# Recurrent chunks in four interleaved streams, each on two banks of partial sums, in place of two streams on four banks each

## What was changed

There are four streams (a to d), each 2 stages behind the one before, and each takes 2 of the 8 tiles in place of 4. Each has one buffer of two banks (Z) in place of four banks. The products of the levels lie in its upper halves, which the turned inputs held before them, and the scores and maps in its lower halves. TensorE therefore waits for the three ScalarE copies of the turned inputs before the scores, and for VectorE's masks of the scores before two groups of level 0. The share of the output that comes from inside the chunk is copied out by VectorE in two instructions, where ScalarE did it in one. The additions of the maps and of the output are merged: one instruction of 128 elements for two of 64. The last product of the output is a 19th stage of its own (K_Y), behind the one that carries the state. The products of the maps are issued in another order, which alternates the two chunks. No arithmetic is added or taken away.

```diff
-        for x in "ab":
+        for x in "abcd":
...
-                "S": [pb("S0"), pb("S1")], "X": pb("X"), "DD": pb("DD"),
+                "Z": ctx.enter_context(nc.psum_tensor(f"k{p}{x}_Z", [P, 2, BANK], F32)),
...
-        K_LV, K_W, K_MAPS, K_STATE, K_OUT = range(3 + 2 * LEVELS, 8 + 2 * LEVELS)
-        STAGES = K_OUT + 1
+        K_LV, K_W, K_MAPS, K_STATE, K_OUT, K_Y = range(3 + 2 * LEVELS, 9 + 2 * LEVELS)
+        STAGES = K_Y + 1
+        WAYS = 4
+
+        LOW, HIGH = slice(2 * P, 3 * P), slice(3 * P, 4 * P)
...
+        def part(Z, bank, half, c, hh):
+
+            return Z[rows(c), bank, half.start + hh * CH:half.start + (hh + 1) * CH]
+
-        PER = NT // 2
+        PER = NT // WAYS
 
         def schedule(stage_of):
 
-            for step in range(PER * STAGES + LAG):
-                for x in range(2):
+            for step in range(PER * STAGES + LAG * (WAYS - 1)):
+                for x in range(WAYS):
                     at = step - LAG * x
                     if 0 <= at < PER * STAGES:
                         n, k = at // STAGES, at % STAGES
-                        stage_of(streams[x], streams[x]["q"], n, 2 * n + x, k)
+                        stage_of(streams[x], streams[x]["q"], n, WAYS * n + x, k)
...
                 if k == 0:
 
                     if n:
-                        pe.wait_ge(q["in_out"], n)
+                        pe.wait_ge(q["y_out"], n)
...
                 elif k == 1:
 
-                    if n:
-
-                        pe.wait_ge(chain["state_added"], 2 * t - 1)
-                        pe.wait_ge(q["y_out"], n)
+                    pe.wait_ge(q["turned_out"], n + 1)
...
                         if l == 0:
-                            pe.wait_ge(q["turned_out"], n + 1)
+                            pe.wait_ge(q["rest_masked"], 2 * n + 1)
...
+                        if l == 0:
+                            pe.wait_ge(q["rest_masked"], 2 * n + 2)
...
                 elif k == K_MAPS:
                     pe.wait_ge(q["w_out"], n + 1)
-                    for c in range(2):
-                        half, bank = rows(c), B["S"][c]
-                        for hh in range(2):
-                            nc.tensor.matmul(bank[rows(hh), 0:CH], WZ[half, hh, 0, :], sc[half, hh, 1, :], start=True, stop=True)
...
-                        last.then_inc(q["q_done"], 1)
-                    for hh, c in tiles:
-                        o = B["X"][rows(c), 2 * P + hh * CH:2 * P + (hh + 1) * CH]
...
+                    for hh in range(2):
+                        for held, streamed, first in ((sc[:, hh, 1, :], WZ[:, hh, 1, :], True), (sc[:, hh, 3, :], tk[:, hh, V, :], False)):
+                            for c in range(2):
+                                nc.tensor.matmul(part(B["Z"], c, LOW, c, hh), held[rows(c)], streamed[rows(c)],
+                                                 start=first, stop=not first)
+
+                    def maps(at, held, streamed, start=True, stop=True):
+                        for hh, c in tiles:
+                            last = nc.tensor.matmul(B["Z"][rows(hh), c, at * CH:(at + 1) * CH], held[rows(c), hh, :],
+                                                    streamed[rows(c), hh, :], start=start, stop=stop)
+                        return last
+
+                    W, Zs = WZ[:, :, 0, :], WZ[:, :, 1, :]
+                    maps(0, W, sc[:, :, 1, :])
+                    maps(1, W, tk[:, :, BE, :])
+                    maps(2, tk[:, :, BE, :], Zs, stop=False)
+                    last = maps(2, tk[:, :, KE, :], tk[:, :, V, :], start=False)
+                    last.then_inc(q["q_done"], 1)
                 elif k == K_STATE:
-                    pe.wait_ge(q["q_out"], 2 * n + 1)
+                    pe.wait_ge(q["q_out"], n + 1)
                     pe.wait_ge(chain["state_added"], 2 * t + 1)
                     step(B, t, 0)
-                else:
-                    pe.wait_ge(q["q_out"], 2 * n + 2)
+                elif k == K_OUT:
                     pe.wait_ge(chain["state_added"], 2 * t + 2)
                     if 2 * t + 1 < NCH - 1:
                         step(B, t, 1)
-                        pe.wait_ge(q["h_added"], 2 * n + 2)
-                    for hh, c in tiles:
+                else:
+                    if 2 * t + 1 < NCH - 1:
+                        pe.wait_ge(chain["state_added"], 2 * t + 3)
+                    for c in range(2):
+                        for hh in range(2):
...
-                elif k == K_MAPS:
-                    act.wait_ge(q["in_done"], n + 1)
-                    nc.scalar.activation(F["y"][:, t, :, :], pair(B["X"][:, 2 * P:3 * P]), ACT.Copy).then_inc(q["in_out"], 1)
...
                 elif k == K_MAPS:
+                    dve.wait_ge(q["q_done"], n + 1)
+                    nc.vector.tensor_tensor(pair(F["qt"][:, t, :]), Z[:, :, 0:CH], pair(F["ar"][:, 1, t * P:(t + 1) * P]), ALU.add)
+                    nc.vector.tensor_copy(F["g"][:, t, :, :], Z[:, :, CH:2 * CH])
                     for c in range(2):
-                        half = slice(t * P + c * CH, t * P + (c + 1) * CH)
-                        dve.wait_ge(q["q_done"], 2 * n + c + 1)
-                        nc.vector.tensor_tensor(F["qt"][:, t, rows(c)], B["S"][c][:, 0:CH], F["ar"][:, 1, half], ALU.add)
-                        nc.vector.tensor_copy(F["g"][:, t, c, :], B["S"][c][:, CH:2 * CH]).then_inc(q["q_out"], 1)
+                        last = nc.vector.tensor_copy(F["y"][rows(c), t, :, :], pair(Z[rows(c), c, LOW]))
+                    last.then_inc(q["q_out"], 1)
...
-                    dve.wait_ge(q["in_out"], n + 1)
+                elif k == K_Y:
                     dve.wait_ge(q["y_done"], n + 1)
-                    for hh in range(2):
-                        last = nc.vector.tensor_tensor(F["y"][:, t, hh, :], B["S"][hh][:, 3 * CH:4 * CH], F["y"][:, t, hh, :],
-                                                       ALU.add)
-                    last.then_inc(q["y_out"], 1)
+                    nc.vector.tensor_tensor(F["y"][:, t, :, :], Z[:, :, 3 * CH:4 * CH], F["y"][:, t, :, :], ALU.add
+                                            ).then_inc(q["y_out"], 1)
```

More of the change, by code:

```diff
@@ L1942, in chunks_phase @@
         names = ("turned turned_out scored masked rest_masked levels d_first d_turned p_done p_out d_done d_ready dt_done dt_ready "
-                 "lv_done lv_out w_done w_out q_done q_out h_added in_done in_out y_done y_out link").split()
-        chain = sems(nc, ctx, " ".join(["state_done state_added"] + [f"{x}_{n}" for x in "ab" for n in names]), f"k{p}_")
+                 "lv_done lv_out w_done w_out q_done q_out h_added y_done y_out link").split()
+        chain = sems(nc, ctx, " ".join(["state_done state_added"] + [f"{x}_{n}" for x in "abcd" for n in names]), f"k{p}_")
         streams = []
-        for x in "ab":
+        for x in "abcd":
             sb = lambda n, s, dt=F32: ctx.enter_context(nc.sbuf_tensor(f"k{p}{x}_{n}", s, dt))
-            pb = lambda n: ctx.enter_context(nc.psum_tensor(f"k{p}{x}_{n}", [P, BANK], F32))
             streams.append({
@@ L1981, in step @@
                 for hh in range(2):
-                    last = nc.tensor.matmul(B["DD"][rows(hh), P + c * CH:P + (c + 1) * CH], F["g"][rows(hh), t, c, :],
+                    last = nc.tensor.matmul(B["Z"][rows(hh), 1 - c, 3 * P:3 * P + CH], F["g"][rows(hh), t, c, :],
                                             ST[rows(hh), 2 * t + c, :], start=True, stop=True)
@@ L1992, in stage @@
                     if n:
-                        pe.wait_ge(q["in_out"], n)
+                        pe.wait_ge(q["y_out"], n)
                     for j, src in enumerate((F["be"][:, tok], F["ke"][:, tok], F["v"][:, tok], F["ar"][:, 0, tok])):
-                        last = nc.tensor.transpose(B["X"][:, j * P:(j + 1) * P], src, T["ident"][:, :])
+                        last = nc.tensor.transpose(B["Z"][:, j // 2, (2 + j % 2) * P:(3 + j % 2) * P], src, T["ident"][:, :])
                     last.then_inc(q["turned"], 1)
                 elif k == 1:
-                    if n:
-                        pe.wait_ge(chain["state_added"], 2 * t - 1)
-                        pe.wait_ge(q["y_out"], n)
+                    pe.wait_ge(q["turned_out"], n + 1)
                     for w, held in enumerate((F["bt"], F["kt"])):
@@ L2005, in stage @@
                             for hh in range(2):
-                                last = nc.tensor.matmul(B["S"][hh][rows(c), w * P:(w + 1) * P], held[rows(hh), chunk(c)],
+                                last = nc.tensor.matmul(B["Z"][rows(c), hh, w * P:(w + 1) * P], held[rows(hh), chunk(c)],
                                                         F["ar"][rows(hh), :, chunk(c)], start=True, stop=True)
@@ L2012, in stage @@
                     for hh, c in tiles:
-                        last = nc.tensor.matmul(B["DD"][rows(c), rows(hh)], Dt[rows(c), hh, :], R["ident2"][rows(c), :],
```

(47 more changed lines are left out.)

7 lines of the change are left out of this document (2 added, 5 removed).

## The program it belongs to

```python
def hybrid_layer(x, ...):
    xn = rmsnorm(x, ln1_g)
    proj = xn @ w_in
    r, k, v, q, kc, vc, ks, vs, kw, vw, gl = jnp.split(proj, cuts, axis=-1)
    y_rw = rwkv7_mix(xn, r, k, v, ...)        # the part that the change touches
    y_nsa = nsa_mix(q, kc, vc, ks, vs, kw, vw, gl, ...)
    x = x + jnp.concatenate([y_rw, y_nsa], axis=-1) @ w_out
    x = x + moe_ffn(rmsnorm(x, ln2_g), ...)
    return x
```

## Where the time went without the edit

| what | value |
|---|---|
| median of 3 runs | 3148.46 us (3148.11 to 3157.32) |
| profiled execution, own time | 3151.38 us |
| its span | 3149.6 us |
| PE busy | 2813.5 us, 89% |
| PEld busy | 2306.5 us, 73% |
| DVE busy | 1498.5 us, 48% |
| ACT busy | 672.4 us, 21% |
| POOL busy | 297.9 us, 9% |
| mean granted TensorE clock | 0.946 |

### Profiler output for the unedited kernel

How to read it: one execution, slowest core, us unless ns; L and a number is a source line. 1 busy time by engine, 2 the same in 40 slices (tenths; PEclk the granted TensorE clock), 3 DMA queues, 4 the chain that set the end, 5 groups by cost and what they waited for, 6 DMA issues and landing times. The chain is left out here.

```text
span 3149.6 us, 66420 instructions
## 1 busy us (share of the span) xinstructions
PE 2813.5 (89%) x26577; PEld 2306.5 (73%) x26578; DVE 1498.5 (48%) x4074; ACT 672.4 (21%) x1457; POOL 297.9 (9%) x473
## 2 busy tenths in 40 slices
PE   6977999888888888895899998999999999999995
PEld 4545545347474747455899998989999999999984
DVE  3424777145757565244455554444444444434321
ACT  2213665122222222121111111111111011101100
POOL 0000000001010101112101110110101101001001
PEclk9987999999998989896999999999999999999997
DMA  5000000100000000715999998998999898878631
GB/s 180 0 3 13 1 1 1 33 21 3 21 3 21 12 11 3 279 54 163 298 337 343 339 337 273 323 289 287 301 292 310 270 294 272 288 245 263 211 107 33
DMA packets 390153, 514.58 MB, mean 163 GB/s; under 512 B 20680, under 2 KB 300904, under 8 KB 389992
## 3 DMA queue, kind: packets, MB, share of 16 engines
q1 hardware_dynamic: 368984, 440.39, 42.3%
q0 software_dynamic: 19568, 67.15, 8.4%
q10 hardware_dynamic: 1440, 4.74, 0.4%
HBM read 471.57 MB, written 40.67 MB: 163 GB/s over the span
## 5 line engine op out<-in xcount | busy, mean ns | idle before, releaser
L531 PE MATMUL x_PU<-x_hT,w 128*64 128x112 f32 (+6 forms) x10496 | 985.9, 279 | 49.5 <-issue 48.4
L531 PEld LDWEIGHTS x_PU<-x_hT,w 128*128 128x128 f32 (+1 forms) x10496 | 971.7, 169 | 64.6 <-issue 55.7
L579 PE MATMUL x_PY<-x_act_T,x_w 128*64 128x112 f32 (+7 forms) x4816 | 508.3, 279 | 0.0
L579 PEld LDWEIGHTS x_PY<-x_act_T,x_w 128*128 128x128 f32 (+1 forms) x4816 | 489.4, 175 | 7.5 <-issue 3.0
L663 ACT ACTIVATE x_sig<-x_glu 128x256 f32<-128x256 f32 x256 | 106.7, 417 | 1314.8 <-DVE x_glu L691 1314.8
L691 DVE TENSOR_SCALAR x_glu<-x_PU,x_bias 128x256 f32<-128x256 f32 x256 | 123.9, 484 | 496.5 <-PE x_PU L531 496.5
L708 DVE TENSOR_SCALAR x_yT<-x_PY,x_bias 128x256 f32<-128x256 f32 x256 | 112.1, 480 | 366.0 <-PE x_PY L579 366.0
L762 POOL DMA_INDIRECT out_rows<-x_ysb,x_idx_out x59 | 95.3, 1615 | 1346.9 <-DVE x_ysb L720 1123.7
L1810 PE MATMUL f_PX<-xnT,f_W 128*128 128x512 f32 x384 | 169.1, 599 | 7.1 <-DMA f_W<-in_w_in 7.0
L1810 PEld LDWEIGHTS f_PX<-xnT,f_W 128*128 128x128 f32 x384 | 73.5, 193 | 99.8 <-issue 93.3
L958 PE MATMUL p_PP<-w_nsa,xnT 128*128 128x512 f32 (+1 forms) x384 | 141.7, 529 | 3.0 <-ACT gates L999 1.5
(11 more groups left out here) (833 smaller groups left out, 3624.2 us busy)
## 6 DMA issues: line engine op xcount, KB each, us to landing
w<-in_moe_w SPq DMA_DIRECT2D x256, 1024.0 KB, 8.5
x_w<-in_moe_w SPq DMA_DIRECT2D x64, 2048.0 KB, 7.8
f_W<-in_w_in SPq DMA_DIRECT2D x12, 512.0 KB
w_nsa<-in_w_in SPq DMA_DIRECT2D x8, 652.0 KB, 14.1
yT<-in_x SPq DMA_DIRECT2D x8, 512.0 KB, 6.5
yT<-in_nsa_cmp_w SPq DMA_DIRECT2D x2, 2048.0 KB, 12.2
wout<-in_w_out SPq DMA_DIRECT2D x8, 512.0 KB, 13.3
x<-in_x ACTq DMA_DIRECT2D x8, 512.0 KB
```

What stands on the lines that cost most here:

```text
L531: last = nc.tensor.matmul(PU[rows, c % 4, side, 0:N], w1[c // 2][:, k, side, cols], hT[:, k, 0:N], start=(k == 0), stop=(k == DC - 1))
L579: last = nc.tensor.matmul(PY[rows, pair % 2, c % 2, 0:N], w2[c // 4][:, k, cols], act_T[:, k, 0:N], start=(k == 0), stop=(k == FC - 1))
```

## Expected

It took round trips between PE, ACT and DVE, with no engine full, to bound the four phases. Levels (6.4 us less) and the rest (13.6 us less) gave 20 us a phase, 80 us in all: 3070 us, range 3046 to 3106 us.

## Measured

The kernel now needs 1.6% less time.

With the change the kernel took 3100.28 us (median of 4 runs, 3097.49 to 3102.84) against 3148.28 us before: a ratio of 0.984, 95% interval 0.9829 to 0.9852. It is faster by 48 us, where 78 us was predicted for the likeliest case.

What follows compares the result with a forecast made beforehand.

Steps and rivals of the forecast that it cites:

- the likeliest case: Whole kernel: 3070 us predicted, range 3046 to 3106 us, with a chance of 0.93 of being faster.
- The limit: Four phases: no engine full (DVE 47.7 of 89 us); two streams await each other's round trips, four should fill the gaps.
- The levels: In each phase: 20 levels, 35.4 us, become 10 of about 2.9 us, 29 us in all, 6.4 us less.
- The rest and the ramps: Each phase outside the levels: 53.6 us becomes 40 us, longer ramps, added stage and new waits included, 13.6 us less.
- VectorE's load: In a phase of 69 us: DVE's work stays near 48 us, with its own waits nearly as full as PE.
- Nothing else changes: Outside the four phases of about 89 us each, 356 us in all, nothing of the kernel is touched.
- The other side: Phases: one late stream holds up three; 44 steps of 2.1 us make 92 us, kernel 3162 us; slower 0.03.
- The sum: Levels 6.4 us and rest 13.6 us less: 20 us for a phase, 80 us for four.

## Review

### Why the prediction was right on the direction and on the mechanism, and 30 us too high on the gain

**The limit.** The prediction said that no engine was full in the four recurrent phases, that the two streams of tiles waited for each other's round trips between TensorE, ScalarE and VectorE, and that four tiles in flight would fill the gaps. That is the main cause of the measured 48 us. The pace went from 10.9 to 8.6 us a tile, which is 8 x 2.3 = 18.4 us in each of the four phases, or 74 us. With the changed code cut back to two streams, everything else of the change kept, the kernel took 3229.9 us, 2.6% more than before. So merging the instructions, repacking the banks, reordering the maps and giving the output's last product its own stage earned nothing without the extra streams.

How much they earn with them is open. The prediction put the new order of the products of the maps at nothing, and it takes 0.9 us of TensorE's time from each tile: the same 48 instructions took 2.0 us before and take 1.1 us after, in the two-stream run too. In the four-stream kernel TensorE goes on to the next group without a wait there, so up to 0.9 of the 2.3 us a tile (an estimate from these rows; at most 29 of the 74 us) can come from the order. No run has four streams and the old order.

**The levels.** It priced a level of four tiles at 2.76 us of TensorE's own issue, 2.9 us with waits. With all four streams in levels the trace shows 2.67 us. The price was right and the assumption behind it was not: the streams stand 2 stages apart, so for much of the time one of them is at its first or last stages while the others are in levels, and then one level took 4.16 us. On average over a tile, whose 19 stages took 34.4 us, two stages took 3.6 us. The levels were not a block of their own to which a rate could be given.

**The rest and the ramps: the step that failed.** It took 40 us for everything outside the levels, ramps included, and so 69 us for a phase of 89 us, a gain of 20 us. (From the first transpose to the last addition a phase took 92.0 us before; the 89 us leave out its ends, so the gains are what can be compared.) A phase got 14.6 us shorter, 92.0 to 77.4 us on average. The better pace is worth 18.4 us, so a gain of 20 us held next to no room for filling and emptying four streams, which takes 8.8 us of a phase where it took 4.8 us before. That is 4 us for each phase and 16 us in all. An experiment confirms that the ramps cost this much: with the streams 1 stage apart in place of 2, the steady pace stayed (34.1 against 34.4 us for four tiles), the ramps fell to 5.5 us, and the kernel took 3083.1 us, 17 us less.

**VectorE's load.** It called VectorE, with its waits on its own results, nearly as full as TensorE. VectorE was busy for 50 of 77 us, TensorE for 65. When 3.6 us of VectorE's work in each phase was moved to ScalarE, the pace and the kernel's time did not move (3100.0 against 3100.3 us). What holds the steady pace at 8.6 us a tile, where TensorE's own issue at 29 ns would be about 6.4 us (220 instructions; an estimate from the rate in the levels), is therefore not VectorE's total. With the streams 3 stages apart the pace got better, to 8.1 us a tile. That distance mixes the two halves of a level, in which the streams ask for different engines; but so does a distance of 1 stage, where the pace stayed at 8.5 us and TensorE waited 7.3 us of a phase for the carried state. Whether the streams' asking for one engine at the same time is a part of the limit is therefore not shown. The waits of one stream in a queue whose order is fixed were seen in the trace and not isolated.

**Nothing else changes: wrong by 7 us.** The prediction summed the four phases alone. The three stretches between them, whose code is the same, grew from 61.6, 61.8 and 61.6 us to 65.1, 63.5 and 63.6 us. TensorE has less to do in the last microseconds of a phase, when three of the four streams are finished, and the granted clock then stands at 0.50 for 6 to 10 us of the next stretch, where it was low for about 4 us before. It falls again later in the stretch; over a whole stretch it was low for about 7 us before, each time, and for about 17, 11 and 11 us after (estimates from mean granted clocks of 0.94, and of 0.87, 0.91 and 0.91). The features' own products show it, for TensorE in the first of these stretches (busy us, mean ns of one). Before:

```profile
L1784 PE MATMUL f_PX<-rw_hwa,rw_w2a 64*128 64x512 f32 x4 | 3.4, 1010 | 0.0
L1780 PE MATMUL f_PX<-rw_blockones,rw_bonus 128*128 128x2 f32 x16 | 1.9, 251 | 1.5 <-PEq L36 1.5
```

After:

```profile
L1784 PE MATMUL f_PX<-rw_hwa,rw_w2a 64*128 64x512 f32 x4 | 3.8, 1094 | 0.0
L1780 PE MATMUL f_PX<-rw_blockones,rw_bonus 128*128 128x2 f32 x16 | 3.5, 352 | 1.7 <-PEq L36 1.7
```

When products without use were added in the tail of each phase, the time at half clock in a stretch fell back to about 7 us, and the stretch, from TensorE's first product in it, to 60.0 to 60.7 us, as before the change (60.5 to 60.7 us), from 62.2 to 63.8 us. So this give-back is shown to be the clock's. That it starts in the tail is borne out in two of the three stretches; behind the third phase the clock was low for 6.7 of the first 16 us all the same, and the time was saved later in the stretch. The Trainium skill, page "TensorE: Matmul & The Clock Gate", section "HAM oscillation — how this bites in real kernels", describes a TensorE that waits between bursts and so begins the next burst at half rate. The traces here agree: with two streams in the changed code, 4 us with TensorE busy for 2.14 us were followed by 10 us at a granted clock of 0.52.

**The other side.** The strongest way to a slower kernel was that waits for the shared banks stretch each of the 44 steps to 2.1 us. A step took 34.4 / 19 = 1.8 us. The waits exist: the state's product waits up to 1.1 us at a time for the copies that share its banks. The Trainium skill, page "PSUM — Partial Sum Buffer", section "PSUM bank collisions raise a hardware error", says that two engines may not touch the same bank and quadrant at once even at different columns, which is why halving the banks of a stream brings waits between products and copies that share no data. No run here tried it without them.

**The sum.** 74 us from the pace, less 16 us of ramps, less 7 us in the stretches between, is 51 us; the spans differ by 50.8 us and the medians by 48.0 us. The forecast summed to 80 us: it had 6 us more for the work itself, and neither the 16 us nor the 7 us. The measured 3100.3 us still lies in its range, 6 us from the slow end. Pace and ramps are split by the first phase; by the mean of the four phases the pace gives 79 us and the ramps take 21 us.

### What to carry to other kernels

When engines take turns on short dependent work, more independent tiles in flight can pay even if each gets fewer buffers, and the test is to cut the number back with everything else kept. To know what the rest of a packed change adds, undo each other part with the new number kept, which was not done here for the order of the maps. Price the steady pace and the filling and emptying as two terms, and choose the distance between the streams by measurement: here 1 stage was better than 2 by 17 us and 3 was no better. Look also at the stretch behind the changed one: here TensorE came out of the thinner tail at half its clock.

### What the runs showed of the hardware that was not expected

- Thin work was enough here to lose the clock, without a long pause. With two streams in the changed code the longest single wait of TensorE, between the first and the last addition of the output, was 1.2 us, and yet the granted clock fell to half three times in a phase, for about 10 us each; the mean clock of a phase was 0.78 in place of 0.93.
- The order of small products matters. The 24 products of the maps, 64 by 64 each, took 2.0 us where 16 of them came in two runs of eight of one chunk, and 1.1 us where the two chunks alternate throughout, with the clock at 1.00 in both.
- In the levels the instructions of 64 by 64 products come at 29 ns each. A product of 128 by 128 in float32 shows as two instructions 0.11 us apart, so that "a few products to keep the clock up", 128 of them in a phase, come to 28 us (an estimate).
